# One contiguous load stream for the input tiles, the input projection's slices and the norm gains

### What does this kernel compute?

```python
h = rms_norm(x, ln_g[i])                       # x * rsqrt(mean(x^2)) * ln_g
proj = h @ w_in[i]                             # (1024, 1024) @ (1024, 3328)
qa, ka, va, ga, qb, kb, vb, gb = jnp.split(proj, list(SPLITS), axis=-1)
...                                            # dilated attention ya, dense GQA yb
y = jnp.concatenate([ya * jax.nn.silu(ga), yb * jax.nn.silu(gb)], axis=-1)
x = x + y @ w_out[i]
x = x + (p[i] @ w_ple[i]) * jax.nn.sigmoid(x @ w_pgate[i])
```

### What was edited?

The host writes one array, `stream`, for each core, with the x tiles and the w_in slices in the order of loading. Every piece is a block of its own in which partition p's n values follow those of partition p-1. The first piece holds ln_g's 8 columns ahead of the first half of x tile 0, so that a partition's part has 520 values instead of 512. The sync queue loads the same pieces in the same order from `stream`; the 8 columns land in the place just before the half tile, where the remainders of the tile's last 64 columns come later. ln_g's transfer on ScalarE's queue is left out, and its semaphore with it. ScalarE scales tile 0 with the column that came along; VectorE copies the 8 columns to `gT` and ScalarE waits for this copy before tile 1. w_out, w_ple and w_pgate are loaded as before.

```diff
+def stream_pieces():
+    pieces = [("x", 0, -KT, KT + 512), ("w", 0, KA, 512), ("x", 0, 512, 512)]
+    for s in range(1, S_OUT):
+        _, k, c0, n, _ = SLICES[s]
+        if s < S_GATES and c0 == KA:
+            pieces.append(("x", k, 0, SEQ))
+        pieces.append(("w", s, c0, n))
+    return pieces
+
+def stream_place(what, index, c0):
+    at = 0
+    for piece in stream_pieces():
+        if piece[:3] == (what, index, c0):
+            return at, piece[3]
+        at += P * piece[3]
...
         def _(sp):
+            def piece(what, index, c0):
+                at, n = stream_place(what, index, c0)
+                return stream[at:at + P * n].rearrange("(p n) -> p n", n=n)
+
             def load_slice(s):
                 w, k, c0, n, _ = SLICES[s]
                 low_free(sp, s)
-                sp.dma_start(loaded(s), weights[w][0, k * P:(k + 1) * P, c0:c0 + n])\
-                    .then_inc(w_in_s[lo_cell(s)], 16)
+                rows = piece("w", s, c0) if w == "in" else weights[w][0, k * P:(k + 1) * P, c0:c0 + n]
+                sp.dma_start(loaded(s), rows).then_inc(w_in_s[lo_cell(s)], 16)
...
                     for c in range(2):
-                        sp.dma_start(x_raw(0, 512 * c, 512 * c + 512), xT[0:P, 512 * c:512 * c + 512])\
-                            .then_inc(x_first[c], 16)
+                        c0 = 512 * c if c else -KT
+                        sp.dma_start(x_raw(0, c0, 512 * c + 512), piece("x", 0, c0)).then_inc(x_first[c], 16)
...
                 if c0 == KA:
-                    sp.dma_start(x_raw(k, 0, SEQ), xT[k * P:(k + 1) * P, :]).then_inc(x_in[k], 16)
+                    sp.dma_start(x_raw(k, 0, SEQ), piece("x", k, 0)).then_inc(x_in[k], 16)
...
         def _(act):
-            act.dma_start(gT, ln_g).then_inc(gain_in, 16)
-
...
-            act.wait_ge(gain_in, 16)
...
-                        act.activation(x_part(0, 0, c0, c1), x_raw(0, c0, c1), ACT.Copy, scale=gT[:, 0:1])\
+                        act.activation(x_part(0, 0, c0, c1), x_raw(0, c0, c1), ACT.Copy, scale=x_raw(0, -KT, 1 - KT))\
                             .then_inc(x_hi, 1)
...
                 if col == KA:
+                    act.wait_ge(gain_set, 1)
                     act.wait_ge(x_in[k], 16)
...
-            dv.wait_ge(gain_in, 16)
+            dv.wait_ge(x_first[0], 16)
+            dv.tensor_copy(gT, x_raw(0, -KT, 0)).then_inc(gain_set, 1)
+            dv.wait_ge(gain_set, 1)
```

More of the change, by code:

```diff
@@ L171, with hybrid_layer @@
 STATS = {1: (0, 1), 4: (1, 4), 5: (4, MT + 1)}
-def hybrid_layer(nc, xT, x_rows, pT, ln_g, w_in, w_out, w_ple, w_pgate, rel_bias,
+def stream_pieces():
[12 more added lines that the diff above has]
+        at += P * piece[3]
+def hybrid_layer(nc, stream, x_rows, pT, w_out, w_ple, w_pgate, rel_bias,
                  gains_c, ident_c, onehot_c, mask_c, cs_c, out):
@@ L296, in hybrid_layer @@
         ps = ctx.enter_context(nc.psum_tensor("ps", [P, 8, 512], F32))
-        gain_in = sem("gain_in")
+        gain_set = sem("gain_set")
         ident_in = sem("ident_in")
@@ L336, in hybrid_layer @@
         sig_done, out_calc, out_dma = sem("sig_done"), sem("out_calc"), sem("out_dma")
-        weights = {"in": w_in, "out": w_out, "ple": w_ple, "pgate": w_pgate}
+        weights = {"out": w_out, "ple": w_ple, "pgate": w_pgate}
         def x_part(part, k, c0, c1):
@@ L1538, in shape_constants, with lay_stream @@
                               for f in (np.cos, np.sin)], axis=1)}
-_SAME = ["w_in", "w_out", "w_ple", "w_pgate", "rel_bias"]
-_ORDER = ["xT", "x_rows", "pT", "ln_g"] + _SAME + ["gains_c", "ident_c", "onehot_c", "mask_c", "cs_c"]
+_SAME = ["w_out", "w_ple", "w_pgate", "rel_bias"]
+_ORDER = ["stream", "x_rows", "pT"] + _SAME + ["gains_c", "ident_c", "onehot_c", "mask_c", "cs_c"]
+def lay_stream(xT, ln_g, w_in):
+    parts = []
+    for what, index, c0, n in stream_pieces():
+        k = index if what == "x" else SLICES[index][1]
+        rows = (xT if what == "x" else w_in)[k * P:(k + 1) * P, max(c0, 0):c0 + n]
+        if c0 < 0:
+            rows = np.concatenate([ln_g.reshape(KT, P).T, rows], axis=1)
+        parts.append(rows.reshape(-1))
+    return np.concatenate(parts)
 def kernel(**inputs):
@@ L1553 @@
         own = order[:OWN]
-        arrays = {"xT": x[order].T, "x_rows": x[order], "pT": p[own].T,
-                  "ln_g": np.asarray(inputs["ln_g"])[0].reshape(KT, P).T}
+        arrays = {"x_rows": x[order], "pT": p[own].T,
+                  "stream": lay_stream(x[order].T, np.asarray(inputs["ln_g"])[0], np.asarray(inputs["w_in"])[0])}
         arrays.update({name: np.asarray(inputs[name]) for name in _SAME})
```

### What did one profiled run look like?

How to read it: one execution, slowest core, us unless ns; L and a number is a source line. 1 busy time by engine, 2 the same in 40 slices (tenths; PEclk the granted TensorE clock), 3 DMA queues, 4 the chain that set the end, 5 groups by cost and what they waited for, 6 DMA issues and landing times.

```text
span 205.3 us, 3121 instructions; the slowest of 8 cores (203.6 to 205.3 us)
## 1 busy us (share of the span) xinstructions
PE 192.6 (94%) x1067; PEld 160.7 (78%) x1067; DVE 152.9 (74%) x268; ACT 132.7 (65%) x250; POOL 66.3 (32%) x94
## 2 busy tenths in 40 slices
PE   7899999999999969998599999999999999999993
PEld 3586888888997959976478878789997998877792
DVE  4468986904967999997999657689878787397841
ACT  2557757612869889899913058479888796644910
POOL 0000000152512210000000899945797996420000
PEclk9999999999999999999789999999999999999999
DMA  5999999996999999637102410068986843689311
GB/s 83 320 273 322 318 303 320 299 232 206 235 290 297 315 322 247 134 99 122 53 24 78 154 53 5 0 146 231 148 197 180 134 108 104 146 156 243 122 51 51
DMA packets 22671, 36.54 MB, mean 178 GB/s; under 512 B 2352, under 2 KB 9264, under 8 KB 22656
## 3 DMA queue, kind: packets, MB, share of 16 engines
q1 hardware_dynamic: 21360, 32.15, 59.8%
q10 hardware_dynamic: 1296, 4.20, 6.0%
HBM read 35.78 MB, written 0.57 MB: 177 GB/s over the span
## 4 chain that ended last, share of the span: by engine, by line
PE 61%; DVE 16%; DMA 8%; ACT 8%; issue 3%; SPq 2%; ACTq 0%
PE ps L1202 13%; PE ps L1203 12%; PE ps L1204 12%; PE ps L1372 7%; PE ps L1357 6%; DMA hT_loaded<-xT_d 5%; DVE w_low L907 4%; PE ps L1331 3%; DMA w_loaded<-w_pgate_d 3%; PE ps L1332 3%; ACT w_high L699 2%; DVE KTB L1011 1%; DVE KTA L1011 1%; PE ps L1211 1%; PE ps L1210 1%
## 5 line engine op out<-in xcount | busy, mean ns | idle before, releaser
L1202 PE MATMUL ps<-w_high,hT 128*128 128x512 f32 (+1 forms) x166 | 60.1, 362 | 0.8 <-DVE w_low L907 0.4
L1203 PE MATMUL ps<-w_high,hT 128*128 128x512 f32 (+1 forms) x166 | 59.1, 356 | 0.0
L1204 PE MATMUL ps<-w_low,hT 128*128 128x512 f32 (+1 forms) x166 | 58.9, 355 | 0.0
L907 DVE TENSOR_TENSOR w_low<-w_loaded,w_high 128x512 fp32r<-128x512 f32 x57 | 38.0, 707 | 11.2 <-ACT w_high L699 11.0
L699 ACT ACTIVATE w_high<-w_loaded 128x512 fp32r<-128x512 f32 x57 | 33.9, 624 | 15.9 <-PE ps L1204 5.9
L1202 PEld LDWEIGHTS ps<-w_high,hT 128*128 128x128 f32 x166 | 31.7, 191 | 6.4 <-issue 1.0
L1204 PEld LDWEIGHTS ps<-w_low,hT 128*128 128x128 f32 x166 | 31.7, 191 | 4.8
L1203 PEld LDWEIGHTS ps<-w_high,hT 128*128 128x128 f32 x166 | 31.6, 190 | 4.2
L631 POOL CAST w_high<-w_loaded 128x512 fp32r<-128x512 f32 (+1 forms) x17 | 10.0, 586 | 60.6 <-PE ps L1204 57.1
L1120 DVE TENSOR_TENSOR PT<-ps,PT 128x512 fp32r<-128x512 f32 (+1 forms) x32 | 18.4, 617 | 4.3 <-ACT PT L847 4.3
L943 DVE SCALAR_TENSOR_TENSOR hT<-hT_loaded,small,hT 128x64 fp32r<-128x64 f32 (+2 forms) x17 | 12.8, 752 | 9.7 <-ACT hT L731 5.7
(11 more groups left out here) (199 smaller groups left out, 381.3 us busy)
## 6 DMA issues: line engine op xcount, KB each, us to landing
w_loaded<-w_in_d SPq DMA_DIRECT2D x48, 256.0 KB, 9.7
x_rows<-x_rows_d ACTq DMA_DIRECT2D x8, 512.0 KB, 8.1
hT_loaded<-xT_d SPq DMA_DIRECT2D x7, 512.0 KB, 12.5
w_loaded<-w_out_d SPq DMA_DIRECT2D x13, 256.0 KB, 3.4
w_loaded<-w_pgate_d SPq DMA_DIRECT2D x13, 256.0 KB, 5.4
U<-strip_scratch SPq DMA_DIRECT2D x8, 216.0 KB, 7.5
w_loaded<-w_in_d SPq DMA_DIRECT2D x8, 128.0 KB, 10.4
U<-strip_scratch SPq DMA_DIRECT2D x8, 128.0 KB, 9.1
```

What stands on the lines that cost most here:

```text
L907: dv.tensor_tensor(low(s), loaded(s), high(s).bitcast(F32), ALU.subtract).then_inc(w_lo_dve, 1)
L1202: pe.matmul(dst, lhs[0], rhs[0], start=first, stop=False, skip_group_check=skip)
L1203: pe.matmul(dst, lhs[1], rhs[0], start=False, stop=False, skip_group_check=skip)
L1204: return pe.matmul(dst, lhs[0], rhs[1], start=False, stop=last, skip_group_check=skip)
```

### How fast was the old version?

| | |
|---|---|
| time, median of 3 runs | 207.4 us (206.92 to 219.99) |
| the profiled execution: its time, its span | 207.16 us, 205.3 us |
| cores | 203.6 to 205.3 us |
| busy share of the span: TensorE, VectorE, ScalarE, GpSimd | 94%, 74%, 65%, 32% |
| DMA | 36.54 MB in 22,671 packets, mean 178 GB/s |
| w_in slices of 256 KB: from issue to landing | 9.7 us (median of 48) |
| x tiles of 512 KB: from issue to landing | 12.5 us (median of 7) |
| ln_g, 4 KB: from issue to landing | 5.7 us |

### What happened to the run time?

The edit cost 4.9% of the run time.

| | time, median | executions | ratio to the kernel before |
|---|---|---|---|
| kernel before | 207.81 us (206.92 to 219.99) | 5 | |
| changed kernel | 217.52 us (216.25 to 217.86) | 5 | 1.049, 95% interval 1.0442 to 1.0537 |

In all five executions of the changed kernel one to three pairs of cores had a mean granted TensorE clock of about 0.88, so this ratio sets executions with a lowered clock against executions of the kernel before without one. Two of the five executions of the kernel before, at 219.71 and 219.99 us, were longer than any of the changed one.

The account below looks back on a forecast made before the run. The prediction took TensorE, not loads, to bound the first 40 us. Regaining its stops at the start and at 18.17 us takes 0.2 to 1.0 us off, likeliest 0.6: from 207.4 to 206.8 us, range 205.8 to 207.9.

Parts of the forecast that it names:

- the sum: TensorE's stops for loads in the first 40 us: 0.2 to 1.0 us off, 0.6 likeliest, from 207.4 to 206.8.
- The rival that was named: First piece and packed order load slower, TensorE's stops double (another 1.0 us), time 208.4 us; no chance of its own.
- The tenth by which the loads were assumed to run quicker: Loads a tenth quicker remove TensorE's 0.45 us stop at 18.17 us for a low part of w_in.
- The mechanism of the gain: Quicker loads give back only the places where TensorE stood still for them, at the start and at 18.17 us.
- its stop of 0.59 us at the start: TensorE idle between warm-up's end at 7.57 and first product at 8.16 us; gain 0.2 us, 0.59 at most.
- the one of 0.45 us at 18 us: TensorE's wait at 18.17 us for a low part of w_in, behind a late x tile; removed by quicker loads.
- The share given to ln_g: At the start, without ln_g's transfer the half tile, landed at about 6.2 us, starts the work 0.2 us earlier.

### Why was the prediction wrong?

The forecast was 206.8 us, 0.6 under the kernel before, in a range of 205.8 to 207.9, with 0.02 for slower by over 2%. The time on record is 217.52 us.

**The main cause of the measured time is TensorE's granted clock.** In the recorded profile cores 0 and 1 fell to 0.81 at about 78.5 us and took 214.4 and 214.1 us; the six others, at a mean clock of 0.990 to 1.000, took 202.5 to 204.6. All five executions had such cores. The kernel before has the same clock: on a chip where all its eleven executions had it, it took 217.92 us and the changed kernel 218.39 (ratio 1.002); on a chip where it was rare in both (2 of 29 and 2 of 13 executions), the executions without it compare at 0.9968 (0.9942 to 0.9994). Like against like, the change moves the time by -0.3% where the clock was kept and by +0.2%, without an interval, where it was lowered; the 4.9% is executions with this clock against executions without. Which chip the recorded comparison ran on is not known.

**The step that failed: the sum took the clock as given.** It was built on one profiled execution whose stretches up to 40 us all show 1.00. The range had no room for another clock, although one of the three measured times of the kernel before, 219.99 us against 206.92 and 207.4, said that executions 6% longer occur in it. That number was not used, neither in the chances nor as a rival with a price. The missing term is the 10 us between the 214 us of a core with the lowered clock and the 204 of one without.

**The rival that was named did not occur.** It was that the first piece, 2,080 bytes a partition, and the packed order load slower. The first half tile landed 2.7 to 3.1 us after its issue on all eight cores, against 2.7 to 3.1 on four cores and 5.5 to 6.3 on the other four before. The tenth by which the loads were assumed to run quicker is there only from 10 to 20 us and on core 4 (328 GB/s instead of 295; 302 to 323 in the mean of the eight cores); from 10 to 40 us the mean is 311 instead of 309.

**The mechanism of the gain was right in part, and the measured gain is too uncertain to confirm its size.** TensorE should get back its stop of 0.59 us at the start in part and the one of 0.45 us at 18 us, 0.6 in all. The stop at the start is gone: three cores had one (0.43, 0.59 and 1.41 us) and none has it in the changed kernel. Yet on core 4 the first product starts only 0.27 us earlier, at 7.89 instead of 8.16, because the warm-up matmuls took 6.91 us there instead of 6.11. Their time differs from core to core without any change, from 5.99 to 7.52 us in the kernel before, so what a core gains at the start is partly luck. The stop at 18 us is gone on core 4 (busy 10.00 us of 10 to 20) but not everywhere. Cores 2, 4 and 6 had it before (0.63, 0.45 and 0.49 us); in the changed kernel cores 3 and 7 have it (0.41 and 0.19), two of the three that start first. This is core 3:

```profile
17.29 0.47 PE L1228 MATMUL ps<-w_high,hT 128*128 128x512 f32 x1 [0.41 <-DVE w_low L930]
```

Without the lowered clock the gain was 0.66 us by the ratio (0.0032 x 207.56), with 0.1 to 1.2 us inside its interval, 0.24 by the medians and 0.4 by the mean span of a core (203.98 us instead of 204.37). The forecast of 0.6 lies inside; more cannot be said.

**The share given to ln_g was wrong.** Its small transfer was to be worth 0.2 us at the start, with the half tile landing 5.5 us after its issue. That landing was read from core 4, one of the four late cores. With the stream kept and ln_g sent by its own transfer again, the ratio was 0.9952 (0.9926 to 0.9977), the same within the intervals. In the changed kernel core 4 has the first half tile and slice rounded at 4.99 us, and TensorE starts at 7.89, when the warm-up lets it. The warm-up is now the limit, and quicker loads there are worth nothing more.

**What is not settled.** On the chip where both kernels always had the lowered clock, 17 of 24 pairs of cores fell with the change and 17 of 44 without; in the recorded comparison five of five executions had it, against two of five of the kernel before that took 219.7 us or more. The change may make a fall likelier; that is not shown. Three explanations were tried. A longer warm-up that kept TensorE unbroken from the start with the old loads had the clock in 0 of 12 executions. Holding TensorE's start until the first remainder was done had it in 6 of 7 with the new loads on the chip where it was otherwise rare, but in 5 of 8 with the old loads on the other, where the kernel before, unheld, had it in 11 of 11; with the old loads the hold did not make the cores start together. These bear on a fall near the start. In the recorded comparison every fallen core had a mean clock of 0.876 to 0.882, which the profiles show for a fall at 79 us (0.881 and 0.882) and not for one at 12 to 15 us (0.851 to 0.860). A longer stop at 72 us, ahead of that place, was followed by no fall on the four cores of one profile that had it.

A further candidate was not tested: the new loads bring the two cores of a pair into step. In the six pairs whose profiles show a fall at 12 to 15 us the two cores took up the first product at most 0.71 us apart; in the profile of the kernel before three of four pairs were 1.15 to 1.68 apart. Being close is not enough, as with the changed kernel two pairs 0.11 us apart kept their clock.

### What carries over to other kernels?

When one execution in three of the kernel before is 6% longer, list each core's clock and span in every execution and count how often it happens in both kernels, on the same chip, before a ratio is read as the change's doing. Contiguous pieces evened out the first loads over the cores, but they are worth only the time TensorE stood still for loads, here 0.1 to 1.2 us of 207. Read a landing time on every core before a sum is built on it: the 5.5 us of one core were 2.7 on another. Look for what becomes the limit next (here the warm-up) before an earlier arrival is counted as gain.

### What did the runs show of the hardware that was not expected?

The clock of 0.81 came to pairs of cores (0 and 1, 2 and 3, 4 and 5, 6 and 7), and a pair could have it while the other pair of its die kept its clock: 0.881 on cores 0 and 1 beside 0.992 and 0.990 on 2 and 3. In the profiles it began between 12 and 15 us or at about 79 us into the execution. The twelve cores on which it began between 12 and 15 us, in three profiles, all had 1.00 again between 172 and 174 us, some 159 us later, eleven of them with TensorE busy from 171 to 174 us; the four on which it began at 79 us kept 0.81 to their end at about 214 us, 135 us later. Nothing here shows what ends it. The Trainium skill, page "TensorE: Matmul & The Clock Gate", section "Seeing it yourself", names a third state beside the two levels that "takes the whole die to K/N = 13/16". The figure agrees with the 0.81 here; the reach does not, since here it was pairs.

How often it came differed between the two chips: the kernel before had it in 2 of 29 executions on one and in 11 of 11 on another.

With the strided loads, one core of each pair got its first half tile and the gains late: the half tile landed 2.7 to 3.1 us after its issue on one core and 5.5 to 6.3 on the other. ScalarE's first scaling starts on cores 0 to 7 of the kernel before at 3.67, 7.16, 3.72, 7.07, 6.47, 4.02, 3.66 and 7.27 us. These are cores 0 and 1, from the timelines of the cores:

```profile
3.67 0.72 ACT L724 ACTIVATE hT<-hT_loaded,small 128x512 fp32r<-128x512 f32 x1 [0.98 <-DMA small<-ln_g_d]
...
7.16 0.72 ACT L724 ACTIVATE hT<-hT_loaded,small 128x512 fp32r<-128x512 f32 x1 [4.47 <-DMA small<-ln_g_d]
```

Which core of a pair is late changes from one execution to the next: with the start held it was core 0 (6.07 us) and not core 1 (4.04). Three of the four late cores had TensorE wait at the start. With the stream and ln_g's own transfer all eight cores scale at 3.81 to 4.92 us, and in the recorded profile of the changed kernel at 3.46 to 3.89.
